# A decoder trunk's first mixer: convolution on VectorE chunk by chunk, attention over four heads at once, sample groups between

## What was changed

VectorE now runs the taps of prompt and samples, one chunk after the other, and starts when chunk 0 has been projected: a and g are projected chunk by chunk, and the gates of chunks 1 to 3 are put between the taps (`GATE_AT`). GpSimd keeps the rotations. q, k and v are projected token tile by token tile. Attention takes a block of the prompt with its four heads at once (all eight score maps, one mask, one maximum, one bias) and the four sample groups lie between those steps; the larger buffers lie in weight slots 0, 1 and 3, which the experts' loads then wait for. Keys and values of the pages are loaded apart. The samples' norm, transposes and out projection come behind the prompt's out projection.

```diff
-            for c in range(CC):
-                await_full(dve, ("a", c)) ...
+            gated(0)
...
-            for j in range(CONV_W):
-                for c in range(CC):
-                    ext, out = up[:, c, j:j + N_PROMPT], acc[:, c, 0:N_PROMPT]
-                    if j == 0:
-                        ins = dve.tensor_scalar(out, ext, cwT[:, c, 0:1], cwT[:, c, CONV_W:CONV_W + 1], ALU.mult, ALU.add)
-                    else:
-                        dve.wait_ge(S["conv_step"], n - CC + 1)
-                        ins = dve.scalar_tensor_tensor(out, ext, cwT[:, c, j:j + 1], out, ALU.mult, ALU.add)
+            for c in range(CC):
+                sums_s = acc[:, c, N_PROMPT:].rearrange("p (b t) -> p b t", b=DEC_B)
+                for j in range(CONV_W):
+                    if (c, j) in GATE_AT:            # [(0, 12), (0, 26), (1, 8)]
+                        gated(GATE_AT.index((c, j)) + 1)
+                    for ext, out in ((up[:, c, j:j + N_PROMPT], acc[:, c, 0:N_PROMPT]), (us[:, c, :, j:j + DEC_T], sums_s)):
+                        if j == 0:
+                            ins = dve.tensor_scalar(out, ext, cwT[:, c, 0:1], cwT[:, c, CONV_W:CONV_W + 1], ALU.mult, ALU.add)
+                        else:
+                            dve.wait_ge(S["conv_step"], n - 1)
+                            ins = dve.scalar_tensor_tensor(out, ext, cwT[:, c, j:j + 1], out, ALU.mult, ALU.add)
...
-            for j in range(CONV_W):
-                pool.tensor_tensor(taps[j % 2], us[:, :, :, j:j + DEC_T], weight[...], ALU.mult).then_inc(S["conv_step_s"], 1)
-                pool.wait_ge(S["conv_step_s"], 2 * j + 1)
-                pool.tensor_tensor(sums_s, taps[j % 2], other, ALU.add).then_inc(S["conv_step_s"], 1)
...
+            def bias_block(i):
+                for q in range(2 * (i + 1)):
+                    await_full(dve, ("S", i, q))
+                diag = scores[i][:, :, i * P:i * P + P]
+                link(dve.tensor_tensor(diag, diag, causal.unsqueeze(1).broadcast_to([P, 8, P]), ALU.add))
+                link(dve.tensor_reduce(mx[:, i, :], scores[i], X, ALU.max))
+                dve.tensor_scalar(nb[:, i, :], mx[:, i, :], -DQK ** -0.5, None, ALU.mult).then_inc(S["S_bias"], 1)
...
+            bias_block(0); keys(0); conv_norm(0); bias_block(1); bias_sample(0); keys(1)
+            weights_block(0); clear_ao(0); weights_sample(0); bias_sample(1)
+            weights_block(1); keys(2); take_o(0); weights_sample(1); conv_norm(1)
+            bias_sample(2); take_o(1); keys(3); clear_ao(1); weights_sample(2)
+            conv_norm(2); bias_sample(3); take_ao(0); weights_sample(3)
...
+            scores_of(0); turn_keys(0); scores_of(1); scores_sample(0); turn_keys(1)
+            turn_w(0); values_of(0); scores_sample(1); values_sample(0); turn_keys(2)
+            turn_w(1); values_of(1); scores_sample(2); values_sample(1); turn_keys(3)
+            scores_sample(3); values_sample(2); values_sample(3)
...
-                if i == 0:
-                    pe.wait_ge(S["ao_done"], 1)
-                claim(pe, ("aoT", i)) ...
...
+            pe.wait_ge(S["ao_done"], 1)              # behind the prompt's out projection
+            for i in range(2):
+                claim(pe, ("aoT", i))
+                for b in range(4):
+                    ins = pe.transpose(bank(("aoT", i))[:, b * P:b * P + P], ao[:, 4 * i + b, :], ident)
+                ins.then_inc(full(("aoT", i)), 1)
...
+            for n in range(2):
+                split_sum(("out0", n, 2), mixT, lambda k: w_block(0, 5 + n)[:, k, :], KD)
...
+        last_in_slot[0][A_EXP] = ("wT", 1, 1)
+        last_in_slot[0][A_MIX] = ("out0", 1, 2)
```

More of the change, by code:

```diff
@@ L286, in plan_mixer_a @@
[L286 to L293, removed]
+            for n, name in enumerate([("xT0", t, i) for t in range(3) for i in range(2)] + [("cw",), ("st", 0), ("st", 1)]
+                                     + [(name, c) for c in range(CC) for name in "ag"]):
+                plan(name, n % 8)
@@ new lines, in plan_mixer_a, with keys @@
+            for n, name in enumerate([("qkv", n, t) for t in range(2) for n in range(2)] + [("qkv", "qk", 2), ("qkv", 2, 0), ("qkv", 2, 1)]):
+                plan(name, 1 + n)
+            for n, name in enumerate([("qkT", n, t) for t in range(3) for n in range(2)] + [("qkv", 2, 2), ("uo", 0), ("uo", 1)]
+                                     + [("cvt", t) for t in range(3)]):
+                plan(name, n % 8)
+            def keys(g, banks):
+                for i, b in enumerate(banks):
+                    plan(("kpT", g, i), b)
@@ new lines, in plan_mixer_a @@
+            for q in range(2):
+                plan(("S", 0, q), 4 + q)
+            keys(0, (6, 7, 6, 7))
+            for q in range(4):
+                plan(("S", 1, q), q)
+            plan(("SS", 0), 6)
+            keys(1, (7, 4, 5, 7))
+            plan(("wT", 0, 0), 4)
+            plan(("O", 0), 5)
+            plan(("SS", 1), 7)
+            plan(("wTs", 0), 6)
+            plan(("AO", 0), 0)
+            keys(2, (1, 2, 3, 1))
+            plan(("wT", 1, 0), 4)
+            plan(("wT", 1, 1), 6)
@@ new lines, in plan_mixer_a @@
+            plan(("O", 1), 5)
+            plan(("SS", 2), 2)
+            plan(("wTs", 1), 7)
+            keys(3, (3, 1, 4, 3))
+            plan(("SS", 3), 6)
+            plan(("wTs", 2), 7)
+            plan(("AO", 1), 2)
+            plan(("wTs", 3), 7)
+            for name, b in ((("att", 0), 1), (("att", 1), 3), (("cT", 0), 4), (("cT", 1), 5), (("cT", 2), 4),
+                            (("out0", 0, 0), 6), (("out0", 0, 1), 7), (("out0", 1, 0), 0), (("out0", 1, 1), 5),
+                            (("aoT", 0), 1), (("aoT", 1), 3), (("out0", 0, 2), 4), (("out0", 1, 2), 2)):
+                plan(name, b)
@@ L437, in build @@
         sm = A["small"]
-        mx, nb, sums = sm[:, 0:2], sm[:, 2:4], sm[:, 4:8].rearrange("p (i m) -> p i m", i=2)
+        mx, nb, sums, rw = (sm[:, c:c + 16].rearrange("p (i m) -> p i m", i=2) for c in (64, 80, 96, 112))
         rr, smx, snb, ssum, srl = sm[:, 8:10], sm[:, 10:11], sm[:, 11:12], sm[:, 12:13], sm[:, 13:14]
@@ L522, in expert_loads @@
                             await_full(sp, last_in_slot[l][s])
+                            if l == 0 and s == A_OUT:
+                                sp.wait_ge(S["u_out"], 16 * 9)
                         else:
@@ L565, in _ @@
             await_full(sp, ("cvt", 2))
[L566 to L570, removed]
+            load_keys(1)
+            load_values(1)
+            for i in range(4):
+                await_full(sp, ("kpT", 0, i))
+            load_keys(2)
+            for i in range(4):
+                await_full(sp, ("kpT", 1, i))
+            load_keys(3)
+            await_full(sp, ("kpT", 2, 0))
+            load_values(2)
+            await_full(sp, ("AO", 0))
+            load_values(3)
             experts(0)
@@ L899, in _, with projected @@
                 act.activation(sig[:, c % 2, :], bank(("g", c))[:, 0:TOK], ACT.Sigmoid).then_inc(read(("g", c)), 1)
[L901 to L904, removed]
             act.dma_start(A["clg"][:, 0:512], a["conv_ln_g"][0].partition_broadcast(P)).then_inc(S["clg_in"], 16)
             act.dma_start(A["clg"][:, 512:1024], a["conv_ln_b"][0].partition_broadcast(P)).then_inc(S["clg_in"], 16)
[L908 to L919, removed]
+            def projected(n, t):
+                await_full(act, ("qkv", n, t))
+                act.activation(qkv[0:SZ[t], t, n * 512:n * 512 + 512], bank(("qkv", n, t))[0:SZ[t], :], ACT.Copy).then_inc(read(("qkv", n, t)), 1)
+            for t in range(2):
+                for n in range(2):
+                    projected(n, t)
+            j = ("qkv", "qk", 2)
+            await_full(act, j)
+            act.activation(qkv[0:64, 2, 0:512], bank(j)[0:64, :], ACT.Copy)
+            act.activation(qkv[0:64, 2, 512:1024], bank(j)[64:128, :], ACT.Copy).then_inc(read(j), 1)
+            projected(2, 0)
+            projected(2, 1)
+            for t in range(3):
+                for n, dst in enumerate((qT, kT)):
                     await_full(act, ("qkT", n, t))
@@ new lines, in keys, with exp_block @@
+            def keys(g):
+                for i in (0, 2):
+                    await_full(act, ("kpT", g, i))
+                    act.activation(kpT[:, i // 2, :, 0:P], bank(("kpT", g, i)).rearrange("p (h t) -> p h t", h=H), ACT.Copy).then_inc(read(("kpT", g, i)), 1)
+            def exp_block(i, heads):
+                n = (i + 1) * P
+                act.wait_ge(S["S_bias"], i + 1)
+                for h in heads:
+                    for m in range(2):
+                        j, c = score_at(i, h, m)
+                        s = map_at(i, h, m)
+                        ins = act.activation(ebuf[i][:, s, :], bank(j)[:, c:c + n], ACT.Exp, bias=nb[:, i, s:s + 1],
+                                             scale=DQK ** -0.5, accum_out=sums[:, i, s:s + 1])
```

(249 more changed lines are left out.)

284 lines of the change are left out of this document (64 added, 220 removed).

## The computation

```python
def _diff_conv_mixer(x, pos, past, conv_buf, layer_idx, w_in, lam_p, subln_g, cw, cb, cg, cbeta, w_out):
    q, k, v, a, g = jnp.split(x @ w_in, [...], axis=-1)           # 5 x 512 columns
    q, k = _rotate(...), _rotate(...)                             # 4 heads x 2 maps x 64
    # samples: 2 pages of 128 past keys and values before the new ones
    att = _rms_norm(_diff_attention(q, k_all, v_all, pos, k_pos, lam), subln_g) * (1.0 - lam_init)
    u = a * jax.nn.sigmoid(g)
    u_ext = jnp.concatenate([conv_buf, u], 1)
    c = lax.conv_general_dilated(u_ext, cw[:, None, :], ...) + cb   # depthwise, 31 taps, 512 channels
    c = jax.nn.silu(_layer_norm(c, cg, cbeta))
    mix = jnp.concatenate([att, c], -1) @ w_out
    return mix, k, v, u_ext[:, -(CONV_W - 1):]

def _diff_attention(...):
    s = einsum('bqhmd,bkhmd->bhmqk', q, k) * scale                # two maps m per head
    p = softmax(where(mask, s, -inf))
    w = p[:, :, 0] - lam * p[:, :, 1]
    return einsum('bhqk,bkhe->bqhe', w, v)
```

## The kernel as it stood

| what | value |
|---|---|
| median of 3 runs | 1361.93 us (1360.56 to 1363.7) |
| profiled execution | 1363.6 us, its span 1361.8 us |
| TensorE busy | 1076.8 us (79%) |
| VectorE busy | 432.8 us (32%) |
| ScalarE, GpSimd busy | 188.0 us, 196.1 us |
| chain that ended last | PE 58%, DMA 21%, DVE 14% |

### Profiler output for the unedited kernel

One profiled execution on the slowest core, in us unless ns is written; L12 is line 12 of the kernel. 1 busy time (PEld: TensorE's weight loads), 2 busy tenths in 40 slices (PEclk: granted clock), 3 DMA queues, 4 the chain that ended last, 5 costly groups with the idle time before them and its releaser, 6 DMA issues.

```text
span 1361.8 us, 13556 instructions
## 1 busy us (share of the span) xinstructions
PE 1076.8 (79%) x4580; PEld 513.6 (38%) x4581; DVE 432.8 (32%) x865; ACT 188.0 (14%) x380; POOL 196.1 (14%) x316
## 2 busy tenths in 40 slices
PE   5995665954977697956999999988991897779790
PEld 4642433442322232314465554634451332223230
DVE  0399544262111111125253434323135111111116
ACT  1011323011111111110111211101010111111110
POOL 1296010012100001000120303020002110001000
PEclk8997666966988899986999999988995898889895
DMA  9601362162999998985392937554322589999953
GB/s 341 257 1 45 124 241 98 62 250 69 379 379 388 372 381 358 401 292 175 106 317 71 305 143 252 196 185 170 120 101 109 216 358 395 384 395 373 402 213 120
DMA packets 81930, 324.96 MB, mean 239 GB/s; under 512 B 8679, under 2 KB 17575, under 8 KB 73557
## 3 DMA queue, kind: packets, MB, share of 16 engines
q1 hardware_dynamic: 59469, 259.69, 49.2%
q0 software_dynamic: 16800, 47.96, 10.2%
q10 hardware_dynamic: 5616, 16.71, 3.5%
HBM read 301.04 MB, written 35.23 MB: 247 GB/s over the span
## 4 chain that ended last, share of the span: by engine, by line
PE 58%; DMA 21%; DVE 14%; issue 3%; SPq 1%; ACT 1%; POOL 1%; ACTq 0%; POOLq 0%; DVEq 0%
DMA ring<-in_w_e_up_dram 15%; PE ps L1607 15%; PE ps L1692 12%; PE ps L1631 6%; DVE scratch L1341 6%; PE ps L2012 4%; PE ps L1912 3%; PE ps L1730 2%; PE ps L1876 2%; DMA scratch<-in_state_ret_dram 2%; DMA ring<-in_w_in_a_dram 1%; DMA out_ret_sample_dram<-scratch 1%; PE ps L1934 1%; PE ps L1923 1%; PE ps L1592 1%
## 5 line engine op out<-in xcount | busy, mean ns | idle before, releaser
L1607 PE MATMUL ps<-ring,scratch 128*64 128x512 f32 x1216 | 292.4, 636 | 84.4 <-DMA ring<-in_w_e_up_dram 78.1
L1607 PEld LDWEIGHTS ps<-ring,scratch 128*64 128x64 f32 x1216 | 100.1, 146 | 248.2 <-issue 247.4
L1692 PE MATMUL ps<-xT,ring 128*128 128x320 f32 x640 | 181.7, 444 | 4.0 <-DMA ring<-in_w_in_a_dram 3.2
L1248 DVE SCALAR_TENSOR_TENSOR scratch<-scratch,ps 64x512 f32<-64x512 f32 x38 | 28.4, 747 | 390.0 <-ACT scratch L823 390.0
L1692 PEld LDWEIGHTS ps<-xT,ring 128*128 128x128 f32 x640 | 123.4, 195 | 62.9 <-issue 16.5
L1631 PE MATMUL ps<-ring,scratch 128*64 128x512 f32 x608 | 138.2, 595 | 2.4 <-ACT scratch L827 2.4
L1341 DVE SCALAR_TENSOR_TENSOR scratch<-scratch 128x256 f32<-128x256 f32 x120 | 75.6, 707 | 0.0
L1631 PEld LDWEIGHTS ps<-ring,scratch 128*64 128x64 f32 x608 | 44.9, 137 | 78.3 <-issue 76.4
L823 ACT ACTIVATE scratch<-ps 64x512 f32<-64x512 f32 x38 | 22.4, 591 | 351.0 <-PE ps L1607 351.0
L1497 DVE SCALAR_TENSOR_TENSOR scratch<-scratch,ps 128x512 f32<-128x512 f32 x64 | 44.0, 687 | 73.0 <-PE ps L1934 65.9
L649 POOL DMA_INDIRECT y_rows<-scratch x20 | 20.2, 1011 | 267.2 <-DVE scratch L1254 267.2
(11 more groups left out here) (323 smaller groups left out, 1030.5 us busy)
## 6 DMA issues: line engine op xcount, KB each, us to landing
ring<-in_w_e_gate_dram SPq DMA_DIRECT2D x32, 2048.0 KB, 12.1
ring<-in_w_e_up_dram SPq DMA_DIRECT2D x32, 2048.0 KB, 17.2
ring<-in_w_e_down_dram SPq DMA_DIRECT2D x32, 2048.0 KB, 10.0
scratch<-in_state_ret_dram POOLq DMA_DIRECT2D x32, 512.0 KB, 6.6
ring<-in_w_in_c_dram SPq DMA_DIRECT2D x8, 2048.0 KB, 14.5
out_ret_sample_dram<-scratch POOLq DMA_DIRECT2D x32, 512.0 KB, 6.5
ring<-in_w_in_a_dram SPq DMA_DIRECT2D x5, 2048.0 KB, 21.6
ring<-in_w_in_c_dram SPq DMA_DIRECT2D x8, 1024.0 KB, 7.8
```

The costliest lines, as they stand in the source:

```text
L1248: dve.scalar_tensor_tensor(hid[HALF[hf], :], sg[HALF[hf], :], tabf[HALF[hf], bass.ds(i, 1), 2], ps[HALF[hf], B_GU + hf, :], ALU.mult, ALU. ...
L1607: ins = pe.matmul(ps[HALF[hf if j else 1 - hf], B_GU + hf, :], xgT[:, k, HALF[hf]], ring[:, slot + j, k * D_FF:(k + 1) * D_FF], start=k == ...
L1692: ins = pe.matmul(bank(j)[:, 0:TOK], w[:, k, k0:k0 + P], xT[:, k, :], start=k == 0, stop=k == KD - 1)
```

## A guess before measuring

Up to the out projection, VectorE's convolution until 138.3 us, then attention's ping-pong with TensorE at a low clock, were taken to set the time. Gains 16 + 23 + 10 - 2 = 47 us gave 1315 us, range 1299 to 1338.

## On the chip

New time over old: 0.9594, so faster.

The changed kernel takes 1305.7 us (median of four runs, 1301.75 to 1312.1) against 1361.24 us before (median of four runs as well): a ratio of 0.9594, 95% interval 0.9549 to 0.9640, so about 55 us less. The forecast was 1315 us (1299 to 1338). The profiled execution took 1308.21 us, its span is 1306.4 us.

The account below looks back on a forecast made before the run.

Parts of the forecast that it names:

- The convolution: First mixer: with the taps on VectorE alone, the convolution's transposes start near 122 us instead of 138.3; gain 16 us.
- The second reason: Convolution: taps start near 32 us, end near 110 us, uncovering TensorE, whose projections fill it beyond 110 us.
- TensorE's work behind 110 us: Convolution: 10.5 us of TensorE work left after 110 us, so the convolution's transposes start near 122 us.
- Attention: After the convolution: 87 us shrink to little more than TensorE's busy time of about 60 us, 64 us; gain 23 us.
- Norms: Norm and transposes after attention: prompt rows normed during the last sample groups; about 6 us remain, gain 10 us.
- The out projection's longer tail: Out projection: the sample tile's later projection lengthens the tail by 2 us.
- The router: Before the experts: they wait for the router, not weights, when they start, so the gain reaches the end whole.
- The prediction's case for a slower kernel: Convolution: VectorE taps keep 0.77 us for another reason, end near 160 us; about 1375 us with attention unchanged; slower 0.05.

## Looking back

### Why the prediction came out near, and which steps missed

The time fell by about 55 us where 47 were forecast. That it came so near is in part luck: convolution and attention gave 6.6 and 10.9 us more than forecast, norms and router 3.3 and 7.1 us less. The main cause of the measured outcome is attention: with the old convolution put back, the kernel still took 29.5 us less than before; with the new convolution alone it took 21.1 us less, and the two add up to nearly the whole.

**The convolution, forecast 16 us, measured 22.6.** The reason given was that GpSimd's taps held VectorE's up: 0.77 us for a prompt tap beside a busy GpSimd, 0.38 us beside an idle one. That was right. Where 13 prompt taps fitted in 10 us beside GpSimd's taps, 35 taps, prompt and small ones in turn, now fit while GpSimd is idle, a pair in 0.57 us where 0.59 was forecast; beside 2.8 us of GpSimd's rotations it is 31. With 62 GpSimd instructions put back beside the taps, results unused, 20 fitted instead of 31, the taps ended at 139.7 instead of 113.1 us and the kernel took 21.9 us more. The Trainium skill, "SBUF — State Buffer", section "Who interferes with whom", states that a VectorE instruction with two SBUF inputs and a GpSimd instruction that reads SBUF exclude each other through a shared read port. The traces agree in the pace, with 13 taps and 13 or 14 GpSimd instructions in the same 10 us before the change, as many of the one as of the other; the port itself is in no record. The second reason was also right: the taps start at 32.6 us, forecast 32, and end at 112.4, forecast 110, and TensorE's projections, not the taps, then decide. The term that was mis-sized is TensorE's work behind 110 us: 10.5 us were counted, read from stretches at a clock of 0.90 and 0.67, and 5.7 us were left, so the convolution's transposes began at 115.7 us instead of 122. From the end of a and g to these transposes TensorE was busy for 62.9 us before and 58.6 us now, without idle time and at a clock of 1.00: the transposes of queries, keys and the convolution's last inputs took 3.8 us where they had taken 6.4, and 1.4 us of other transposes now lie ahead of a and g.

**Attention, forecast 23 us, measured 33.9.** The mechanism was right: one step for four heads and sample groups between take out waits. The size was off, because the forecast took the 60 us of busy time as fixed and 64 us as the least. Busy time at a granted clock of 0.68 is no floor. With waits cut from 26.6 to 11.7 us the clock rose to 0.93 and the same instructions took 41.7 us: 15 us of the gain are shorter waits, 19 us shorter busy time. Of the waits, 13.0 us had been for the samples' weights from VectorE; with the groups between the prompt's steps none is left. Whether TensorE comes to attention busy made little difference to its length: with the old convolution, after a wait for the taps, attention took 53.6 us, and 53.1 us with GpSimd put to work beside the new taps, after a wait of 24.9 us; with the old attention behind the new convolution it took 91.8 us. The order inside does matter: with the sample groups behind the prompt blocks instead of between, TensorE waited 15.6 us for weights where it had waited 2.7, attention took 66.2 us at a mean clock of 0.82, and the kernel took 11.5 us more. The other 21.1 us of attention's gain remained. The sum of the waits alone does not set the clock, and what does stays open: with the groups behind, TensorE was idle for 21.5 of 66.2 us, as large a share as the 26.6 of 87.3 us before the change, and yet its mean clock was 0.82 and not 0.68.

**Norms, forecast 10 us, measured 6.7.** The samples' norm did leave the path. That the prompt rows are normed while TensorE finishes the last sample groups held only in part: the prompt's sums of squares stand behind the last sample group's exponentials and the convolution's activations in ScalarE's order, so ScalarE's part of the path runs from 163.6 to 171.9 us with two loads of its function tables of 1.28 us each in it, while attention's TensorE work ends at 169.1 us; the transposes follow.

**The out projection's longer tail, forecast 2 us lost, measured 1.5.** Right.

**The router, forecast 0, measured 7.1 us lost. This step failed.** It said that the experts wait for the router, not for weights, when they start, "so the gain reaches the end whole". The first half holds, but the router itself waits for a table of 290 KB. The change put the transposed results of attention and convolution into a weight slot, so that three loads of 2 MB waited for the end of the out projection and left at 215 us together; the table, asked for at 224.4 us, landed 22.3 us later instead of 12.8, and VectorE waited 9.8 us for it. With the transposed results moved back to scratch memory the table landed after 12.8 us again and the kernel took 7.0 us less than the changed kernel beside it (1302.95 against 1309.98 us).

The prediction's case for a slower kernel, taps that keep 0.77 us without GpSimd's, did not come: a prompt tap and a small one together took 0.57 us with GpSimd idle.

### What to carry to other kernels

Before giving GpSimd a share of elementwise work, look at what VectorE's instructions take beside it and without it: here a prompt tap cost twice as much beside it, and VectorE alone, with the samples' work added, was through sooner. A busy time measured at a low granted clock is not a floor, since filling the waits can shorten the instructions too. And when a buffer moves into a slot that a later load waits for, look at what else is asked for at the moment the slot comes free: a small transfer behind 6 MB of weights can hold up a stage that needs no weights.

### What the runs showed of the hardware

That GpSimd's work halves the pace of VectorE's taps was in the trace of before; how it falls on taps of two sizes was not. With 62 GpSimd instructions put back beside the taps the 128x64 taps took 504 ns on average, the 128x256 taps 488 ns:

```profile
L1394 DVE SCALAR_TENSOR_TENSOR scratch<-scratch 128x64 f32<-128x64 f32 x119 | 60.0, 504 | 0.0
L727 POOL TENSOR_TENSOR scratch<-scratch 128x256 f32<-128x256 f32 x61 | 58.1, 952 | 4.8
L1394 DVE SCALAR_TENSOR_TENSOR scratch<-scratch 128x256 f32<-128x256 f32 x119 | 58.0, 488 | 0.4 <-DVE scratch L1375 0.2
```

Without them they took 287 and 491 ns. By their records the small taps alone grew longer; but without GpSimd's work neighbouring records overlap (0.78 us for a pair of which 35 instructions fit in 10 us), so this does not split the wait between them. The pace does give an estimate of the whole: in 10 us, 10 pairs ran beside 11 GpSimd instructions, and 10 pairs alone take 5.7 us, which leaves 0.39 us for each GpSimd instruction. The kernel before gives the same: 0.77 us for a prompt tap beside one, 0.38 us without.

TensorE's mean clock over attention went with the order of the work there rather than with what went before: 0.87 to 0.93 in five traces of the new order, of which the two where TensorE had waited for the taps have 0.88 and 0.91, and 0.68 and 0.67 in the old order, after a waiting and after a busy TensorE. What went before showed at the start: 0.68 in the first 9.6 us with the old convolution ahead, 0.93 in the first 9.3 us of the changed kernel.
